# A decoder block with a mixture of experts: the experts' lists of tokens hold 64 bytes per entry in place of 4

## The chip, the core and the metric

The kernel runs on one core of a Trainium2 chip. The metric is the device time of one execution in microseconds (us). TensorE does the matrix products, VectorE and ScalarE work on elements, GpSimd does small work and issues the indirect transfers, and SyncE issues most of the plain ones. All transfers, of whichever engine, run on the core's 16 DMA engines.

## What is computed

One block over 1024 tokens of width 1024: two kinds of attention beside one another (the mixer), then a layer of 32 experts of which each token takes 4, then a gated input. What matters here is how tokens reach the experts:

```python
logits = xn @ w_router + b_router
top_vals, top_idx = lax.top_k(logits, 4)          # 4 of 32 experts for each of 1024 tokens
gates = softmax(top_vals)
# the tokens of each expert, gathered in rows:
h = xf[row_tok] @ w1[e] + b1[e]
y = swiglu(h) @ w2[e] + b2[e]
out[row_tok] += y * gate
```

## The kernel before, in words

The program has three phases, each with one instruction stream per engine that is written out by hand, and a barrier of all engines between two phases.

**The mixer** (`phase_mixer`) does the projections and both attentions, and at its end the output projection, tile by tile of 128 tokens (t = 0 to 7). For each tile TensorE does the projection in two halves (`m_proj` and `m_score` on L735), VectorE adds the block's input, which SyncE loads again into `m_kT` for each tile (L359, L975), ScalarE and VectorE normalise the sum, TensorE computes the router's logits (L756), and VectorE picks the four largest and the place of the token in the list of each expert (`lists_i`, L1002).

**The lists** lie in memory outside the core: `scratch_lists` has 1024 places for each of 32 experts and 256 more, one number each. SyncE clears it while the third pair of heads is at work (L331); it clears the 23 parts of the experts' result `scratch_y` in the same queue (L295). GpSimd then scatters the token numbers, four indirect transfers of 128 entries for each tile (L619), each behind VectorE's `lists_i` of that tile. When the last tile is routed, VectorE makes the table of passes, and SyncE issues the loads of the first expert's weights (L80, four chunks of 1 MB), still in the mixer's block. At the block's end each engine drains and waits for the others (L94, and the barrier at L2176).

**The experts** (`phase_experts`) run in passes of up to 224 tokens. At the start SyncE loads the biases (`e_y`, L1229) and waits until the four first chunks have landed (L1233), after which ScalarE may split them into a high part (L1413) and VectorE into a low part (L1549). ScalarE's queue there holds two such splits, one of the biases, two more splits, a copy of biases, and then the copy of the turned x (L1418). GpSimd fetches the pass's part of the list (`e_rows_i`, L1713) and gathers the tokens' rows by it (`e_x_rows`, L1722); TensorE turns the rows (L1262). In each pass GpSimd does this for the pass after, when TensorE has freed the row buffer.

**The finish** gathers the experts' rows back, adds them and does the gated input. It does not touch the lists.

Of the kernel before, what the change touches and what calls it, by code (L numbers as in the profile page):

```python
# [6 lines left out]
F32 = mybir.dt.float32  # L7
F32R = mybir.dt.float32r
I32 = mybir.dt.int32
# [7 lines left out]
P = 128  # L17
D = 1024
T = 1024
KD = D // P  # L20
NT = T // P
# [8 lines left out]
E_ = 32  # L30
TOPK = 4
# [7 lines left out]
Y_ROWS = -(-NPASS * BR // (4 * P)) * 4 * P  # L39
# [28 lines left out]


EARLY = 4  # L70


def load_chunk(sp, dram, e, to, c):
# [10 lines left out]
def phase_mixer(nc, dram, g, sem):  # L84
# [9 lines left out]
    with ExitStack() as ctx:  # L94
# [6 lines left out]
        def s(name):  # L101
            return sem(f"m_{name}")
# [39 lines left out]
        zero_rows = sb("zero_rows", [P, (E_ * T + 2 * P) // P], I32)  # L142
        w_r = sb("w_r", [P, KD, E_])
# [4 lines left out]
        tokens = g["tokens"]  # L148
# [18 lines left out]
        lists_i = g["lists_i"]  # L167
# [4 lines left out]
        pass_start = g["pass_start"]  # L172
# [86 lines left out]
        def _(sp):  # L259
# [66 lines left out]
            for u in range(1, NU):  # L326
                if u == N_DIFF - 1:
                    load_negc(N_DIFF)
                if u == 2:
                    sp.wait_ge(s("zeros"), 2)  # L330
                    sp.dma_start(dram["lists"].rearrange("(p n) a -> p (n a)", p=P), zero_rows[:, :]).then_inc(s("lists_zero"), 16)  # L331
                    sp.dma_start(w_r[:, :, :], dram["w_router"][0].rearrange("(k p) n -> p k n", p=P)).then_inc(s("w_r"), 16)
                    sp.dma_start(b_r[:, :], dram["b_router"][0].partition_broadcast(P)).then_inc(s("w_r"), 16)
                    sp.dma_start(g_moe[:, :], dram["g_moe"][0].partition_broadcast(P)).then_inc(s("w_r"), 16)
                    sp.dma_start(earlier[:, :], dram["c_before"]).then_inc(s("w_r"), 16)
                    sp.dma_start(tokens[:, :], dram["c_tokens"]).then_inc(s("w_r"), 16)
                for group in range(3 * u + 3, min(3 * u + 6, 3 * NU)):
                    load_w(group)
                    if group == 3 * u + 3 and u >= N_DIFF:
                        load_negc(u + 1)  # L340
                    clear_rows(group - 6)
# [218 lines left out]
        @block.gpsimd  # L560
        def _(pool):
            nc.gpsimd.memset(g["minus_half"][:, :], -0.5).then_inc(s("half"), 1)
            nc.gpsimd.memset(zeros[:, :], 0.0).then_inc(s("zeros"), 1)
            nc.gpsimd.memset(zero_rows[:, :], 0).then_inc(s("zeros"), 1)
            nc.gpsimd.iota(experts_i[:, :], pattern=[[1, E_]], base=0, channel_multiplier=0).then_inc(s("iota"), 1)
            nc.gpsimd.iota(place_no_i[:, :], pattern=[[1, 1]], base=0, channel_multiplier=1).then_inc(s("iota"), 1)
            nc.gpsimd.memset(ones[:, :], 1.0).then_inc(s("iota"), 1)
            nc.gpsimd.memset(wf_raw[:, :, :], 0.0).then_inc(s("zeros"), 1)
            pool.wait_ge(s("half"), 1)
            for t in range(NT):  # L570
                pool.wait_ge(s("mean"), t + 1)
                nc.gpsimd.tensor_tensor(rstd[:, t:t + 1], rstd[:, t:t + 1], g["minus_half"][:, 0:1], ALU.pow).then_inc(s("rstd"), 1)

            def cos_part(i):
                u, n, h = pieces[i]
                at = slice(h * HALF, (h + 1) * HALF)
                pool.wait_ge(s("evicted"), i + 1)
                if u >= 2:
                    pool.wait_ge(s("score0"), (u - 1) * NT)
                    pool.wait_ge(s("score1"), (u - 1) * NT)  # L580
                nc.gpsimd.tensor_tensor((qT, kT)[n][u % 2][:, at], half_raw[through_raw.index(i) % 2][:, :], cos[:, at],
                                        ALU.mult).then_inc(s("cos_part"), 1)

            def diagonal(b):
                u, st = divmod(b, NT)
                pool.wait_ge(s(f"negc{u % 2}"), 32 * ((u - N_DIFF) // 2) + 32)
                for m in range(2):
                    pool.wait_ge(s(f"max{m}"), b - 1)
                    ins = nc.gpsimd.tensor_tensor(negc_d[b % 2][m][:, :], negc[u % 2][m][:, st * P:(st + 1) * P],
                                                  mask[:, T - P:T], ALU.add)  # L590
                ins.then_inc(s("negc_d"), 1)

            pool.wait_ge(s("sin"), 2)
            for i in range(4):
                cos_part(i)
            for n in range(LAST_STEP):
                if n >= 3 and n - 3 < NG and is_diff(n - 3):
                    b = n - 3
                    pool.wait_ge(s("o_mean"), b + 1)
                    nc.gpsimd.tensor_tensor(o_ss[:, b % 4:b % 4 + 1], o_ss[:, b % 4:b % 4 + 1], g["minus_half"][:, 0:1],  # L600
                                            ALU.pow).then_inc(s("o_rstd"), 1)
                i = piece_ends(n)
                if i is not None and i in roped:
                    cos_part(i)
                if n + 1 < NG and not is_diff(n + 1):
                    diagonal(n + 1)
                if 0 <= n - OUT < NT:
                    t = n - OUT
                    pool.wait_ge(s("h_mean"), t + 1)
                    nc.gpsimd.tensor_tensor(h_rstd[:, t % 2:t % 2 + 1], h_rstd[:, t % 2:t % 2 + 1], g["minus_half"][:, 0:1],  # L610
                                            ALU.pow).then_inc(s("h_rstd"), 1)
                if 0 <= n - OUT - 3 < NT:
                    t = n - OUT - 3
                    if t == 0:
                        pool.wait_ge(s("lists_zero"), 16)
                        pool.wait_ge(s("w_r"), 80)
                    pool.wait_ge(s("lists"), t + 1)
                    for k in range(TOPK):
                        nc.gpsimd.indirect_dma_start(  # L619
                            out=dram["lists"], out_offset=bass.IndirectOffsetOnAxis(ap=lists_i[:, t, k:k + 1], axis=0),  # L620
                            in_=tokens[:, t:t + 1], in_offset=None).then_inc(s("scattered"), 16)

        @block.tensor
        def _(pe):
# [529 lines left out]
def phase_experts(nc, dram, g, sem, free):  # L1154

    with ExitStack() as ctx:
        def sb(name, shape, dt=F32):
            return ctx.enter_context(nc.sbuf_tensor(f"e_{name}", shape, dt))
# [15 lines left out]
        PB = 2  # L1174
# [5 lines left out]
        sel = sb("sel", [P, P], F32R)  # L1180
        b1_cols = sb("b1_cols", [P, NF, 2, E_])
        b1_e = sb("b1_e", [P, NF, 2, 1])
        rows_i = [sb(f"rows_i{b}", [P, 1], I32) for b in range(PB)]
        x_rows = sb("x_rows", [P, PB, D])
        xT = sb("xT", [P, KD, 2, BR], F32R)
        part = [sb(f"part{n}", [P, 2, BR]) for n in range(2)]
# [8 lines left out]
        y = sb("y", [P, PB, D])  # L1195
# [929 lines left out]
def constants():  # L2125

    k = np.arange(P)
    ident = np.eye(P, dtype=np.float32)
    mask = np.zeros((P, T), np.float32)
    mask[:, T - P:][k[None, :] > k[:, None]] = NEG  # L2130
    inv = np.zeros((P, 1), np.float32)
    rot = np.zeros((P, P), np.float32)
    half = ROT // 2
    for h in range(0, P, HD):
        for n in range(half):
            f = np.float32(500000.0) ** np.float32(-2.0 * n / ROT)
            inv[h + n] = inv[h + half + n] = f
            rot[h + half + n, h + n] = -1.0
            rot[h + n, h + half + n] = 1.0
    before = (k[:, None] < k[None, :]).astype(np.float32)  # L2140
    tokens = (np.arange(NT)[None, :] * P + k[:, None]).astype(np.int32)
    return {"c_ident": ident, "c_mask": mask, "c_inv_freq": inv, "c_rot": rot, "c_before": before,
            "c_tokens": tokens}


def build(nc, dram, out):
    for name, shape, dt in (("negc", (N_FOX, T), F32), ("mix", (KD, P, T), F32), ("h1", (T, D), F32), ("hn", (T, D), F32),
                            ("lists", (E_ * T + 2 * P, 1), I32), ("y", (Y_ROWS, D), F32)):
        dram[name] = nc.dram_tensor(f"scratch_{name}", shape, dt, kind="Internal").ap()
    with ExitStack() as ctx:  # L2150
        sems = {}
# [13 lines left out]
        def sb(name, shape, dt=F32):  # L2165
            return ctx.enter_context(nc.sbuf_tensor(name, shape, dt))
# [3 lines left out]
             "table": sb("table", [1, 3 * NPASS + 1], I32)}  # L2170
        with ExitStack() as routing:
            for name, shape, dt in (("onehot", [P, NT, TOPK, E_], F32), ("place", [P, NT, TOPK], F32), ("first", [P, NT, TOPK], F32),
                                    ("pass_start", [P, E_], F32), ("tokens", [P, NT], I32), ("lists_i", [P, NT, TOPK], I32)):
                g[name] = routing.enter_context(nc.sbuf_tensor(name, shape, dt))
            phase_mixer(nc, dram, g, sem)
            nc.all_engine_barrier()  # L2176
            phase_experts(nc, dram, g, sem, free)
# [32 lines left out]
```

## Time and profile before

| what | us |
|---|---|
| median of 3 runs | 2620.97 |
| lowest and highest | 2616.98 and 2627.48 |
| the profiled execution | 2626.09 |
| its span in the profile | 2624.4 |
| TensorE busy in the span | 2444.4 |
| VectorE busy | 1687.3 |
| ScalarE busy | 1370.7 |
| GpSimd busy | 287.7 |

The span runs from the first to the last instruction of the profiled execution; 1.7 us of its time lie around it. Busy time of TensorE is that of pipelined matrix products and no measure of its peak. An idle time is read with its releaser, that is, with what ended it. The time of a transfer from its issue to its landing is that from the issuing instruction to the semaphore's full count.

### The profile page before, as it was taken

The numbers are of one execution on the slowest core, as the hardware profiler recorded it, in microseconds if no ns is written. First come the engines' busy times: TensorE is split into PE (matmuls) and PEld (weight loads), VectorE is DVE, ScalarE is ACT, GpSimd is POOL, SyncE is SP. The second block draws the span as 40 slices with busy tenths as digits, with TensorE's granted clock in tenths as the row PEclk, the third lists the DMA queues.
The fourth block names the chain that finished last, engine by engine and source line by source line (L and its number), as shares of the span: only waits on it lengthen the run. The fifth ranks groups of instructions, "written<-read, shape, count | busy, mean of one in ns | idle before, by whom it ended". The sixth has DMA issues, their size and how long they took to land. (4 is left out here: it accounts for less than half of the span.)

```text
span 2624.4 us, 38731 instructions
## 1 busy us (share of the span) xinstructions
PE 2444.4 (93%) x12202; PEld 1974.1 (75%) x12203; DVE 1687.3 (64%) x2611; ACT 1370.7 (52%) x1843; POOL 287.7 (11%) x359
## 2 busy tenths in 40 slices
PE   6899999998974999999999999999999999999598
PEld 5566677776863777879887878789788998897476
DVE  6465553344355787776777776776667667766386
ACT  3344444444213566655656656665556555656342
POOL 1111111010141000000000000000000000000144
PEclk9999999998976999999999999999999999999799
DMA  4054434415738999876969966986769666768943
GB/s 125 9 183 145 144 98 145 137 38 181 194 70 235 321 359 346 315 250 214 354 219 348 328 244 222 348 291 220 264 216 347 220 217 225 252 220 306 342 156 125
DMA packets 331655, 588.51 MB, mean 224 GB/s; under 512 B 17496, under 2 KB 106072, under 8 KB 331520
## 3 DMA queue, kind: packets, MB, share of 16 engines
q1 hardware_dynamic: 306016, 506.53, 55.9%
q0 software_dynamic: 16192, 47.11, 5.7%
q10 hardware_dynamic: 9376, 33.95, 3.8%
q8 instruction: 41, 0.67, 0.1%
q14 instruction: 30, 0.25, 0.0%
HBM read 500.98 MB, written 86.56 MB: 224 GB/s over the span
## 5 line engine op out<-in xcount | busy, mean ns | idle before, releaser
L1549 DVE TENSOR_TENSOR e_lo<-raw,e_hi 128x2048 fp32r<-128x2048 f32 x346 | 791.0, 2287 | 191.9 <-ACT e_hi L1413 188.8
L1413 ACT ACTIVATE e_hi<-raw 128x2048 fp32r<-128x2048 f32 x346 | 657.8, 1911 | 203.9 <-PE e_prod L1351 91.3
L1311 PE MATMUL e_prod<-e_xT,e_hi 128*128 128x448 f32 x1456 | 486.5, 385 | 1.7 <-ACT e_y L1440 1.7
L1313 PE MATMUL e_prod<-e_xT,e_lo 128*128 128x224 f32 x1664 | 410.6, 267 | 0.0
L1289 PE MATMUL e_prod<-e_hi,e_xT 128*128 128x512 f32 x1216 | 396.1, 397 | 0.0
L1313 PEld LDWEIGHTS e_prod<-e_xT,e_lo 128*128 128x128 f32 x1664 | 326.8, 196 | 6.0 <-issue 2.1
L1311 PEld LDWEIGHTS e_prod<-e_xT,e_hi 128*128 128x128 f32 x1456 | 283.5, 195 | 22.0 <-ACT e_y L1440 5.0
L1289 PEld LDWEIGHTS e_prod<-e_hi,e_xT 128*128 128x128 f32 x1216 | 230.0, 189 | 54.4 <-issue 1.9
L1289 PE MATMUL e_prod<-e_lo,e_xT 128*128 128x512 f32 x608 | 241.4, 397 | 0.0
L1351 PE MATMUL e_prod<-e_hi,e_act_hi 128*128 128x512 f32 x568 | 229.8, 405 | 0.0
L1351 PE MATMUL e_prod<-e_lo,e_act_hi 128*128 128x512 f32 x568 | 224.1, 395 | 0.0
L1351 PE MATMUL e_prod<-e_hi,e_act_lo 128*128 128x512 f32 x568 | 224.1, 395 | 0.0
L1722 POOL DMA_INDIRECT e_x_rows<-scratch_hn,e_rows_i x66 | 64.8, 983 | 1318.6 <-PE e_turned L1262 1295.9
L1649 DVE TENSOR_TENSOR e_h<-e_prod,e_part 128x448 f32<-128x448 f32 x104 | 64.5, 621 | 145.4 <-ACT e_part L1481 145.4
L637 PE MATMUL m_proj<-m_x_hi,m_w_hi 128*128 128x512 f32 x344 | 142.8, 415 | 0.1
L637 PE MATMUL m_proj<-m_x_lo,m_w_hi 128*128 128x512 f32 x344 | 137.6, 400 | 0.0
L637 PE MATMUL m_proj<-m_x_hi,m_w_lo 128*128 128x512 f32 x344 | 137.4, 399 | 0.0
L1329 PE MATMUL e_prod<-raw,e_act_whole 128*128 128x512 f32 x304 | 136.7, 592 | 0.0
L1289 PEld LDWEIGHTS e_prod<-e_lo,e_xT 128*128 128x128 f32 x608 | 115.1, 189 | 28.5
L1351 PEld LDWEIGHTS e_prod<-e_hi,e_act_lo 128*128 128x128 f32 x568 | 107.1, 189 | 25.2
L433 ACT ACTIVATE raw<-m_turned 128x128 f32<-128x128 f32 (+7 forms) x96 | 62.3, 649 | 121.6 <-PE m_turned L690 121.6
L1351 PEld LDWEIGHTS e_prod<-e_hi,e_act_hi 128*128 128x128 f32 x568 | 107.1, 189 | 23.2
(341 smaller groups left out, 3856.2 us busy)
## 6 DMA issues: line engine op xcount, KB each, us to landing
raw<-in_w_e_dram SPq DMA_DIRECT2D x388, 1024.0 KB, 9.7
scratch_y<-m_zeros SPq DMA_DIRECT2D x23, 2048.0 KB, 10.5
scratch_y<-e_y ACTq DMA_DIRECT2D x32, 512.0 KB, 8.2
m_w_raw<-in_w_in_dram SPq DMA_DIRECT2D x24, 512.0 KB, 4.4
scratch_y<-e_y ACTq DMA_DIRECT2D x13, 384.0 KB, 9.5
raw<-in_x_dram SPq DMA_DIRECT2D x8, 512.0 KB, 4.0
m_w_raw<-in_w_out_dram SPq DMA_DIRECT2D x8, 512.0 KB, 4.8
m_kT<-in_x_dram SPq DMA_DIRECT2D x8, 512.0 KB, 5.7
```

Of the source, the lines that this page charges most:

```text
L433: nc.scalar.activation(probT[b % 2][m][:, 0:k, :], turned[:, 0:k, :], ACT.Copy).then_inc(s("probT"), 1)
L637: ins = nc.tensor.matmul(out, w[group % 2][:, k, :], x[:, k, h * HALF:(h + 1) * HALF], start=k == 0 and j == 0, stop=k == KD - 1 and j == 2)
L1289: ins = nc.tensor.matmul(out, xT[:, half * KH + k, v, 0:P], w[:, k, :], start=False, stop=half == 1 and k == KH - 1 and i == 2)
L1311: nc.tensor.matmul(out[:, :, 0:BR], w_hi[:, k, cols], xT[:, kk, :, :], start=kk == 0, stop=False)
L1313: ins = nc.tensor.matmul(out[:, 1, 0:BR], w_lo[:, k, cols], xT[:, kk, 0, :], start=False, stop=False)
L1329: ins = nc.tensor.matmul(prod[j][:, 0, :], act_whole[:, k, :], raw[c % RAW][:, k, :], start=False, stop=k == KH - 1)
L1351: ins = nc.tensor.matmul(prod[j][:, b, :], a[:, half * KH + k, b * P:(b + 1) * P], w[:, k, :], start=half == 0 and k == 0 and i == 0, stop ...
L1413: nc.scalar.activation(hi[c % (AHEAD + 1)][:, :, :], raw[c % RAW][:, :, :], ACT.Copy).then_inc(s("hi"), 1)
L1549: nc.vector.tensor_tensor(lo[slot][:, :, :], raw[c % RAW][:, :, :], hi[slot][:, :, :].bitcast(F32), ALU.subtract).then_inc(s("lo"), 1)
L1649: nc.vector.tensor_tensor(h[f % 2][:, :, :], prod[f % 3][:, :, 0:BR], part[f % 2][:, :, :], ALU.add).then_inc(s("h"), 1)
L1722: nc.gpsimd.indirect_dma_start(out=x_rows[0:m, b, :], out_offset=None, in_=dram["hn"], in_offset=bass.IndirectOffsetOnAxis(ap=rows_i[b][0: ...
```

## The change

Each entry of a list becomes 16 equal numbers, 64 bytes, in place of one of 4 bytes. The scatter's source `tokens` holds each token number 16 times, so that the scatter writes 64 bytes per entry; the fetch reads 64 bytes per entry, and the gather takes the first number of each. The lists grow from 129 KB to 2064 KB, and the lists of two experts next to each other lie 64 KB apart in place of 4 KB. The clear has the form of a clear of `scratch_y`: 2048 pieces of 1032 bytes, read 16 times from the same zeros. The instructions of every engine stand in the same order as before; only the shapes of the clear, the tokens' load, the scatters and the fetches differ.

```diff
+LINE = 16
@@ SyncE, mixer, u == 2
-sp.dma_start(dram["lists"].rearrange("(p n) a -> p (n a)", p=P), zero_rows[:, :]).then_inc(s("lists_zero"), 16)
+sp.dma_start(dram["lists"].rearrange("(p n) a -> p (n a)", p=P).rearrange("p (a n) -> p a n", a=LINE),
+             zero_rows[:, :].unsqueeze(1).broadcast_to([P, LINE, (E_ * T + 2 * P) // P])).then_inc(s("lists_zero"), 16)
...
-sp.dma_start(tokens[:, :], dram["c_tokens"]).then_inc(s("w_r"), 16)
+sp.dma_start(tokens[:, :, :], dram["c_tokens"]).then_inc(s("w_r"), 16)
@@ GpSimd, mixer
 nc.gpsimd.indirect_dma_start(
     out=dram["lists"], out_offset=bass.IndirectOffsetOnAxis(ap=lists_i[:, t, k:k + 1], axis=0),
-    in_=tokens[:, t:t + 1], in_offset=None).then_inc(s("scattered"), 16)
+    in_=tokens[:, t, :], in_offset=None).then_inc(s("scattered"), 16)
@@ experts
-rows_i = [sb(f"rows_i{b}", [P, 1], I32) for b in range(PB)]
+rows_i = [sb(f"rows_i{b}", [P, LINE], I32) for b in range(PB)]
@@ constants and buffers
-"c_tokens": tokens
+"c_tokens": np.repeat(tokens[:, :, None], LINE, axis=2)
-("lists", (E_ * T + 2 * P, 1), I32)
+("lists", (E_ * T + 2 * P, LINE), I32)
-("tokens", [P, NT], I32)
+("tokens", [P, NT, LINE], I32)
```

## Rows read from the trace of the kernel before

**Rows 1.** The page's group of the gather: busy us, mean ns | idle us before.

```profile
L1722 POOL DMA_INDIRECT e_x_rows<-scratch_hn,e_rows_i x66 | 64.8, 983 | 1318.6 <-PE e_turned L1262 1295.9
```

**Rows 2.** Stretches: length, busy PE PEld DVE ACT POOL, clock granted, DMA share, GB/s.

```profile
690.00:700.00 10.00, 10.00 (x60) 8.59 (x58) 5.79 (x23) 3.39 (x6) 2.00 (x3) 1.00 0.66 230
700.00:740.00 40.00, 38.73 (x212) 32.20 (x210) 16.08 (x51) 7.34 (x14) 14.39 (x13) 1.00 0.94 137
792.00:804.00 12.00, 0.00 (x0) 0.00 (x0) 0.00 (x0) 0.00 (x0) 0.00 (x0) 0.50 0.83 68
804.00:812.00 8.00, 0.00 (x0) 0.00 (x0) 3.36 (x5) 0.00 (x0) 1.15 (x2) 0.50 1.05 390
```

**Rows 3.** Line 619, scatters at 748, at 772 and the last two: ns, landings.

```profile
DMA to landing us min/median/max: 4.1/4.1/4.1
...
L619 POOL DMA_INDIRECT scratch_lists<-tokens,lists_i x1: 952/952/952, 771.7 to 771.7; - x1
...
DMA to landing us min/median/max: 9.4/9.4/9.4
...
L619 POOL DMA_INDIRECT scratch_lists<-tokens,lists_i x2: 954/956/958, 786.4 to 787.6; - x2
...
DMA to landing us min/median/max: 14.6/14.7/14.7
```

**Rows 4.** Line 94, the drains at the mixer's end: ns, and when started.

```profile
L94 POOLq DRAIN  x1: 22323/22323/22323, 781.3 to 781.3; - x1
...
L94 SPq DRAIN  x1: 130/130/130, 793.5 to 793.5; - x1
```

**Rows 5.** Line 359, the reloads of x issued at 692.5 and at 725.8 us.

```profile
DMA to landing us min/median/max: 4.7/4.7/4.7
...
DMA to landing us min/median/max: 14.4/14.4/14.4
```

**Rows 6.** VectorE and TensorE in order of time: start, us, instruction, idle before.

```profile
740.30 0.69 DVE L975 TENSOR_TENSOR raw<-m_proj,m_kT 128x512 f32<-128x512 f32 x1 [7.10 <-DMA m_kT<-in_x_dram]
...
709.97 1.87 PE L756 MATMUL m_proj<-m_w_r,m_mix 128*128 128x32 f32 x16
...
712.95 0.48 PE L735 MATMUL m_proj<-m_x_hi,m_w_hi 128*128 128x512 f32 x1
...
741.05 2.66 PE L756 MATMUL m_proj<-m_w_r,m_mix 128*128 128x32 f32 x16 [1.74 <-DVE raw L975]
...
745.97 0.78 PE L735 MATMUL m_proj<-m_x_hi,m_w_hi 128*128 128x512 f32 x1
...
753.01 0.40 PE L735 MATMUL m_score<-m_x_hi,m_w_hi 128*128 128x512 f32 x1
...
758.61 1.87 PE L756 MATMUL m_proj<-m_w_r,m_mix 128*128 128x32 f32 x16
```

**Rows 7.** A stretch, columns as in rows 2: the low clock.

```profile
741.00:749.00 8.00, 7.95 (x35) 7.37 (x36) 5.18 (x21) 2.45 (x5) 1.30 (x2) 0.57 0.57 109
```

**Rows 8.** DMA queues from 787 to 790 us: packets, MB, share of 16 engines.

```profile
q0 software_dynamic: 64, 0.00, 1.6%
```

**Rows 9.** SyncE in order of time after the clear, and landings of line 295.

```profile
162.78 0.43 SPq L336 DMA_DIRECT2D tokens<-in_c_tokens_dram  x1
...
180.39 0.38 SPq L279 DMA_DIRECT2D m_w_raw<-in_w_in_dram  x1
...
DMA to landing us min/median/max: 9.3/10.8/13.1
```

**Rows 10.** The passage to the experts in order of time.

```profile
790.41 3.03 SPq L80 DMA_DIRECT2D raw<-in_w_e_dram  x4
...
815.18 3.71 ACT L1413 ACTIVATE e_hi<-raw 128x2048 fp32r<-128x2048 f32 x2 [38.59 <-SPq L1233]
...
822.12 1.97 PE L1262 MATMUL e_turned<-ident,e_x_rows 128*128 128x128 f32 x8
...
826.44 1.02 ACT L1418 ACTIVATE e_xT<-e_turned 128x1024 fp32r<-128x1024 f32 x1 [0.40 <-issue]
```

More of the change, by code:

```diff
@@ L2142, in constants @@
     return {"c_ident": ident, "c_mask": mask, "c_inv_freq": inv, "c_rot": rot, "c_before": before,
-            "c_tokens": tokens}
+            "c_tokens": np.repeat(tokens[:, :, None], LINE, axis=2)}
 def build(nc, dram, out):
     for name, shape, dt in (("negc", (N_FOX, T), F32), ("mix", (KD, P, T), F32), ("h1", (T, D), F32), ("hn", (T, D), F32),
-                            ("lists", (E_ * T + 2 * P, 1), I32), ("y", (Y_ROWS, D), F32)):
+                            ("lists", (E_ * T + 2 * P, LINE), I32), ("y", (Y_ROWS, D), F32)):
         dram[name] = nc.dram_tensor(f"scratch_{name}", shape, dt, kind="Internal").ap()
@@ L2172, in build @@
             for name, shape, dt in (("onehot", [P, NT, TOPK, E_], F32), ("place", [P, NT, TOPK], F32), ("first", [P, NT, TOPK], F32),
-                                    ("pass_start", [P, E_], F32), ("tokens", [P, NT], I32), ("lists_i", [P, NT, TOPK], I32)):
+                                    ("pass_start", [P, E_], F32), ("tokens", [P, NT, LINE], I32), ("lists_i", [P, NT, TOPK], I32)):
                 g[name] = routing.enter_context(nc.sbuf_tensor(name, shape, dt))
```

## The prediction

> **What bounds the kernel now.** I read the span and the groups first. From some 830 us of the span's 2624.4 us to near its end runs the loop over the experts. In that loop the two operations that touch the changed lists are far off the path: GpSimd stood idle 1295.9 us in all ahead of its 66 row gathers because TensorE had not yet freed the buffer [rows 1]. Fetching 64 bytes in place of 4 per entry there is hidden, so the loop only moves in time as a whole. What the change can win or lose lies in the last tiles of the mixer and at the passage to the experts, and I read these by stretches, by DMA landings and in order of time.
>
> The stretches show something odd [rows 2]. From 690 to 700 us the DMA engines moved 230 GB/s at a busy share of 0.66. From 700 to 740 us, with scatters of the lists in flight, they were busier (0.94) and moved 137. From 792 to 804 us, with nothing to do but load the first expert's weights, they were 0.83 busy and moved 68. From 804 to 812 us the same loads ran at 390. Something holds up other transfers, and it ends at about 803 us. What ends there is the scatter: the last of the 32 was issued at 787.6 us and landed 14.7 us later, at 802.3; one that followed a pause landed in 4.1 us [rows 3]. GpSimd's drain at the end of the mixer's block ran from 781.3 us for 22.3 us, to 803.6; SyncE's own had ended at 793.6 [rows 4]. So the barrier between mixer and experts waits for the scatter's landing.
>
> The same is seen in the mixer. The reload of x for a tile took 4.7 us to land when issued at 692.5 us, before the first scatter and 14.4 us when issued among scatters, at 725.8 [rows 5]. It is waited for: VectorE stood 7.10 us until 740.30, and TensorE 1.74 us behind it [rows 6], after which the granted clock was 0.57 of full speed from 741 to 749 us against 1.00 from 700 to 740 [rows 2, 7].
>
> **Why it is the small writes.** In the 3 us from 787 to 790 us the scatter's 64 packets took 1.6% of 16 engines [rows 8], 0.016 x 16 x 3 = 0.8 us of engine time, yet they landed over 14 us after their issue. The wait is behind the engines, where the data is written. It is not the number of pieces either: a clear of y writes 2048 pieces of 1 KB and lands in 9.3 to 13.1 us [rows 9], while a scatter writes 128 pieces of 4 bytes and several of them block other transfers for 12 us. What is left is their size (4 bytes, up to 16 of them into the same 64) or their addresses (32 lists 4 KB apart). No row shows a write of 64 bytes, so its price is bounded from two sides: it costs as much as a 4-byte one and nothing changes (gain 0), or it no longer queues and lands in the 4.1 us of the undisturbed scatter. I take the latter: every write in this trace that is at least as large as a piece of y behaves like its bytes, and a 64-byte entry shares its 64 bytes with no other, if the buffer starts at a multiple of 64.
>
> The Trainium skill has rules for both sides. "DMA: Bandwidth & Descriptors", section Specifications, puts the limit for read-modify-write in the DMA engine at 512 bytes; by it 64 bytes are as bad as 4, which is the first rival below. "Collectives: The Full Stack", Rules for kernel authors, asks for buffers aligned to 32 bytes to prevent a hardware read-modify-write; by it 64 bytes are whole, and the sum below holds. The packets' small engine time agrees better with the second; no row here decides.
>
> **The change, part by part.**
> 1. The mixer's tail. The reload issued at 725.8 us would land 4.7 us later, at 730.5, before TensorE needs it. Then TensorE's 1.74 us of idle time goes, and with it, I expect, the low clock behind it. Router and transposes took 745.97 - 741.05 = 4.92 us there, and 712.95 - 709.97 = 2.98 two tiles before: 1.94 us. The half projection behind them took 753.01 - 745.97 = 7.04 us, and the next one 758.61 - 753.01 = 5.60: 1.44 us [rows 6]. Together **5.1 us**. If the clock falls anyhow, only the 1.74 remain.
> 2. The passage. In the 12 us from 792 to 804 us the weight loads moved 12 x 68 = 0.82 MB, which at 390 GB/s takes 2.1 us: **9.9 us** [rows 2]. The barrier comes earlier by the same amount: SyncE reaches it at 793.6 and GpSimd, with its last scatter landing 4.1 us after 787.6, at about 793, in place of 803.6 [rows 3, 4]. So the bias loads, the list fetch and the gather move with the weights. What starts the experts is ScalarE's split of the first weights at 815.18 us, behind the loads issued from 790.41, and its in-order queue up to the copy of x at 826.44, which waited 0.40 us; TensorE had turned x by 822.12 + 1.97 = 824.1 [rows 10]. The gather thus has 2 us to spare, and widening the fetch costs nothing up to that.
> 3. Clearing the lists, 2 MB in place of 129 KB. It becomes one more clear of y: 2048 pieces in some 10 us. SyncE has issued the small loads behind it by 163.2 us and then stands until 180.39 for the next weight load [rows 9]. The 17 us of slack take it; priced **0**, at most 10 us if that cover went.
> 4. The tokens' load (64 KB for 4 KB) stands in the same slack. GpSimd still issues 32 scatters of 128 rows at 0.95 us each [rows 3], and 66 fetches; their descriptors are as many as before: **0**.
>
> Sum: 5.1 + 9.9 = 15.0 us. The profiled execution took 2626.1 us, 5.1 over the median of 2621.0. Taken from its own time that gives 2611.1; from the median, **2606 us**, 0.57% less. A measurement of this kernel tells about 0.5% (13 us) from no change, so the forecast is only just on the faster side.
>
> **The rivals.**
> - *The write stays slow.* What is paid is the write below some limit larger than 64 bytes. For it: no row shows 64-byte writes; against: small engine time. Then stalls, drain and loads stay, and the time is 2621 us.
> - *Half of it.* The landing falls from 14.7 to some 8 us. The drain then ends near 797 us and the loads are blocked some 5 of 12 us; the reload lands at about 8 us and TensorE's stall is gone or not. The gain is 5 to 11 us: about 2613 us.
> - *Slower: spread addresses.* The lists are now 64 KB apart, and the 128 writes of a scatter go to 128 places of 64 bytes where some 32 neighbourhoods shared them before. If the price is per place and not per small write, a scatter lands more slowly. The last 12 are issued from 771.7 and land from 781.1 to 802.3 us, 1.9 us each by the first and last landing [rows 3]. The time is longer by 13 us as soon as they take 1.6 times that, and at twice the price the drain ends 21 us later, with the reloads late in two or three more tiles at some 2 us each: about 2647 us. For it: even now the scatters back up. Against: pieces at 2048 places (the clear) do not.
>
> **How the numbers follow.** Full gain, 0.62: 2606 us; 2609 if the clock falls anyhow (1.7 + 9.9 us), 2604 if the loads run through the whole 12 us; with some 4 us of spread between medians (the runs shown lie 10.5 us apart) 2600 to 2613. The others: half 0.12; stays slow 0.16; slower 0.10. The range from 2598 to 2624 leaves out the slower case and little else. Faster by over 0.5%: some four fifths of the full case and a little of the half, 0.52. Slower: 0.10. Within 0.5%: the rest, 0.38.
>
> **What would show it.** Right: scatters landing in 4 to 6 us throughout, the reload of the fourth tile in about 5 us, no VectorE wait on it, no low clock from 741 us, GpSimd's drain ending with SyncE's, over 350 GB/s as soon as the first weights start, and ScalarE's first split some 15 us earlier than 815 us. Wrong: landings still over 10 us; or short landings with the first split as late as before, which would put the block elsewhere; or SyncE's weight load at 180 us later, which would mean that the clearing is not covered.

## The result and the profile after

The changed kernel took 2600.28 us (median of 4 runs, 2595.51 to 2600.99), the kernel before 2621.99 in the same comparison. The ratio is 0.9907, with a 95% interval of 0.9891 to 0.9924, so the gain is 24 us (20 to 29) where 15 were forecast; the two medians lie 21.7 us apart. Most of the forecast's steps came as described. One term was missing, about 13 us, and it has nothing to do with lists.

Lines of the changed kernel lie 2 below those of before. The first view is by stretches, with the columns of [rows 2].

```profile
690.00:700.00 10.00, 10.00 (x60) 8.63 (x59) 4.46 (x21) 3.40 (x6) 0.94 (x2) 1.00 0.53 178
700.00:740.00 40.00, 39.39 (x216) 33.02 (x215) 19.20 (x55) 7.35 (x14) 15.48 (x14) 1.00 0.46 152
788.00:792.00 4.00, 0.00 (x0) 0.00 (x0) 1.49 (x1) 0.00 (x0) 0.79 (x2) 0.50 0.94 351
792.00:796.00 4.00, 0.00 (x0) 0.00 (x0) 1.87 (x5) 0.00 (x0) 0.36 (x1) 0.50 1.06 383
741.00:749.00 8.00, 8.00 (x49) 6.93 (x49) 5.42 (x21) 2.45 (x5) 2.70 (x3) 1.00 0.42 132
```

From 700 to 740 us the DMA engines are 0.46 busy where they were 0.94 [rows 2], and they move more. The first weights run at 351 GB/s from their start, where 12 us at 68 GB/s came first. The clock from 741 to 749 us is 1.00 where it was 0.57 [rows 7].

Next come all 32 scatters of the changed kernel and then the reload of x issued at 727.2 us, both with their landings, and the drains at the mixer's end.

```profile
L621 POOL DMA_INDIRECT scratch_lists<-tokens,lists_i x32: 954/959/2007, 699.7 to 783.8; - x32
...
DMA to landing us min/median/max: 2.1/2.1/6.7
```

```profile
L361 SPq DMA_DIRECT2D m_kT<-in_x_dram x1: 345/345/345, 727.2 to 727.2; - x1
...
DMA to landing us min/median/max: 4.8/4.8/4.8
```

```profile
L95 POOLq DRAIN  x1: 10002/10002/10002, 777.5 to 777.5; - x1
...
L95 SPq DRAIN  x1: 128/128/128, 789.0 to 789.0; - x1
```

The median landing is 2.1 us, and the reload takes 4.8 us where it took 14.4 [rows 3, 5]. GpSimd's drain takes 10.0 us in place of 22.3 and ends at 787.5, ahead of SyncE's own [rows 4].

In order of time, VectorE and TensorE at the mixer's tail:

```profile
735.13 0.69 DVE L977 TENSOR_TENSOR raw<-m_proj,m_kT 128x512 f32<-128x512 f32 x1 [0.54 <-PE m_proj L737]
```

```profile
740.54 1.87 PE L758 MATMUL m_proj<-m_w_r,m_mix 128*128 128x32 f32 x16
...
754.80 1.87 PE L758 MATMUL m_proj<-m_w_r,m_mix 128*128 128x32 f32 x16
```

And the passage to the experts:

```profile
786.59 2.31 SPq L81 DMA_DIRECT2D raw<-in_w_e_dram  x4
791.16 1.20 POOL L1715 DMA_DIRECT2D e_rows_i<-scratch_lists  x2 [6.38 <-issue]
...
800.33 3.71 ACT L1415 ACTIVATE e_hi<-raw 128x2048 fp32r<-128x2048 f32 x2 [27.54 <-SPq L1235]
...
807.26 1.97 PE L1264 MATMUL e_turned<-ident,e_x_rows 128*128 128x128 f32 x8
811.59 1.02 ACT L1420 ACTIVATE e_xT<-e_turned 128x1024 fp32r<-128x1024 f32 x1 [0.41 <-issue]
...
817.37 0.63 PE L1291 MATMUL e_prod<-e_hi,e_xT 128*128 128x512 f32 x1
```

VectorE's wait of 7.10 us for the reload [rows 6] has become 0.54 us for TensorE. ScalarE's first split starts at 800.33 where it started at 815.18 [rows 10]. The first expert product starts 14.87 us earlier than before, where it stood at 832.24. The list's fetch (L1715) follows 7.34 us behind the last scatter; before it came 18.05 us behind it:

```profile
787.63 0.95 POOL L619 DMA_INDIRECT scratch_lists<-tokens,lists_i  x1 [0.30 <-issue]
805.68 1.19 POOL L1713 DMA_DIRECT2D e_rows_i<-scratch_lists  x2 [17.09 <-issue]
```

The surprise stands behind it. I take the loop from the first expert product to SyncE's first load for the finish (L1748, after L1750). This is one stretch each of before and of after, with TensorE's busy time and number of products first, then those of the other engines:

```profile
832.24:2452.94 1620.70, 1596.91 (x7900) 1323.19 (x7898) 1173.06 (x1370) 982.27 (x1102) 96.79 (x125) 1.00 0.78 277
```

```profile
817.37:2425.05 1607.68, 1585.80 (x7900) 1319.49 (x7898) 1172.87 (x1370) 982.76 (x1102) 97.93 (x125) 1.00 0.79 279
```

The same 7900 products take 11.1 us less of TensorE, at the same clock, while VectorE and ScalarE are as busy as before; the loop is 13.0 us shorter. The groups of products (busy us, mean ns) show that it comes in small pieces, before and after:

```profile
L1311 PE MATMUL e_prod<-e_xT,e_hi 128*128 128x448 f32 x1456 | 486.5, 385 | 1.7 <-ACT e_y L1440 1.7
...
L1351 PE MATMUL e_prod<-e_hi,e_act_hi 128*128 128x512 f32 x568 | 229.8, 405 | 0.0
```

```profile
L1313 PE MATMUL e_prod<-e_xT,e_hi 128*128 128x448 f32 x1456 | 481.3, 382 | 1.6 <-ACT e_y L1442 1.5
...
L1353 PE MATMUL e_prod<-e_hi,e_act_hi 128*128 128x512 f32 x568 | 227.5, 400 | 0.0
```

Of the span's 25.9 us, then, 14.9 lie ahead of the experts and 13.0 in their loop; the finish took 2.0 us more (171.5 to 173.5 us; it varied from 169.8 to 174.5 over all the runs below).

### The profile page after: what moved, and what is told of

It is laid out like the page before. It is cut to its first block and busy times, and to the rows that moved or that the text cites. A ratio compares the mean times of both kernels' runs of the same rounds, so it can differ in the third digit from the quotient of the medians.

```text
span 2598.5 us, 38731 instructions
## 1 busy us (share of the span) xinstructions
PE 2432.6 (94%) x12202; PEld 1968.1 (76%) x12203; DVE 1687.4 (65%) x2611; ACT 1371.5 (53%) x1843; POOL 288.5 (11%) x359
## 5 line engine op out<-in xcount | busy, mean ns | idle before, releaser
L1313 PE MATMUL e_prod<-e_xT,e_hi 128*128 128x448 f32 x1456 | 481.3, 382 | 1.6 <-ACT e_y L1442 1.5
```

The source lines that it names most:

```text
L1313: nc.tensor.matmul(out[:, :, 0:BR], w_hi[:, k, cols], xT[:, kk, :, :], start=kk == 0, stop=False)
```

## The experiments

Two things were to be explained: the loop, and what made the old writes slow. Four measures serve for all runs. *Gap* is from the start of the last scatter to the fetch of the list, *lead* from the first scatter to the first expert product, *loop* as above, and the ratio is against the kernel before on the same chip, with its 95% interval. *Moved* is how many bytes further the rows' tiles (`e_x_rows`, `e_xT`, the activations, `e_y`) lie from the weights' tiles (`e_hi`, `e_lo`) in each partition of the core's memory than they did before. An entry of "4 in 64" is 4 bytes written, with 64 from one entry to the next. Gap, lead and loop are those of the one profiled execution of each run, and single executions differ by some us (that of e10 is 3.3 us faster than the median of its run). The gap has a floor: in the changed kernel the barrier waits for SyncE, so a gap near 7.4 says only that the scatter no longer comes last. The last three scatters of e13 land after 3.8 to 4.0 us and those of the change after 2.1, with gaps of 7.45 and 7.34.

| run | moved | entry; lists apart | gap | lead | loop | ratio |
|---|---|---|---|---|---|---|
| before | 0 | 4 in 4; 4 KB | 18.05 | 133.9 | 1620.7 | 1 |
| the change | 64 | 64 in 64; 64 KB | 7.34 | 117.7 | 1607.7 | 0.9907 (0.9891, 0.9924) |
| e1 | 64 | as before | 18.35 | 133.8 | 1608.2 | 0.9958 (0.9942, 0.9973) |
| e2 | 0 | as the change | 7.31 | 117.2 | 1619.0 | 0.9940 (0.9927, 0.9953) |
| e3 | 64 | as the change | 7.44 | 117.2 | 1611.7 | 0.9887 (0.9873, 0.9902) |
| e4 | 64 | 4 in 64; 64 KB | 7.31 | 117.3 | 1609.2 | 0.9919 (0.9905, 0.9934) |
| e5 | 0 | 32 in 32; 32 KB | 7.38 | 117.4 | 1617.5 | 0.9935 (0.9911, 0.9959) |
| e6 | 0 | 16 in 16; 16 KB | 7.37 | 117.1 | 1618.1 | 0.9943 (0.9922, 0.9965) |
| e7 | 0 | as before | 17.83 | 133.5 | 1620.7 | 1.0001 (0.9990, 1.0013) |
| e8 | -32 | as before | 17.85 | 129.5 | 1617.4 | 1.0010 (0.9997, 1.0022) |
| e9 | 32 | as before | 18.47 | 133.6 | 1617.5 | 0.9997 (0.9987, 1.0007) |
| e10 | 64 | as before | 18.52 | 133.0 | 1605.6 | 0.9970 (0.9957, 0.9982) |
| e11 | 0 | 8 in 8; 8 KB | 7.45 | 117.9 | 1617.2 | 0.9952 (0.9935, 0.9969) |
| e12 | 64 | 4 in 4; 64 KB | 7.56 | 118.1 | 1607.8 | 0.9916 (0.9899, 0.9932) |
| e13 | 64 | 4 in 4; 4160 bytes | 7.45 | 118.4 | 1609.6 | 0.9920 (0.9889, 0.9950) |
| e14 | 64 | 4 in 4; 8 KB | 38.90 | 160.7 | 1610.5 | 1.0084 (1.0056, 1.0112) |
| e15 | 0 | as before, other place | 20.10 | 137.9 | 1619.8 | 1.0033 (1.0014, 1.0052) |
| e16 | 128 | as the change | 7.36 | 117.3 | 1613.1 | 0.9924 (0.9899, 0.9949) |
| e17 | 0 | 4 in 8; 8 KB | 7.33 | 118.7 | 1617.9 | 0.9955 (0.9939, 0.9970) |
| e18 | 64 | 4 in 4; 4160 bytes | 8.81 | 119.5 | 1609.5 | 0.9925 (0.9912, 0.9939) |

### The loop: addresses or the fetch

The wider `tokens` and `rows_i` push the experts' tiles along in the core's memory: the first `e_hi` from byte 72768 of a partition to 73248, `e_xT` from 157376 to 157920. That is 480 bytes for the weights' tiles and 544 for the rows' tiles.

**e1**, the kernel before with room alone:

```diff
-rows_i = [sb(f"rows_i{b}", [P, 1], I32) for b in range(PB)]
+rows_i = [sb(f"rows_i{b}", [P, 16], I32) for b in range(PB)]
...
+("tokens_room", [P, 15 * NT], I32)
```

> The kernel before, with room alone added: an unused tile beside the token numbers and row-number tiles of 16 columns of which one is used, so that the experts' tiles lie at the SBUF addresses that they have in the changed kernel (480 to 544 bytes further per partition). Lists, scatter and fetch stay 4 bytes wide. Theory A (the 13 us of the experts' loop come from where its SBUF tiles lie): the loop, from the first expert matmul to the loads issued ahead behind it, takes about 1608 us in place of 1621, the first expert matmul stays at 831 to 832 us, the last scatter writes still take about 14 us, and the time is about 9 to 13 us shorter, a ratio of 0.995 to 0.997. Theory B (the loop gains from its fetch of 64-byte rows) and theory C (from where the buffers lie in DRAM): no change, a ratio of 0.999 to 1.001 and a loop of 1621 us.

**e2**, the changed kernel with the experts' tiles at their old addresses:

```diff
-("tokens", [P, NT, LINE], I32)
+("tokens_room", [P, NT], I32)
...
+tokens = sb("tokens", [P, NT, LINE], I32)
...
 wide = sb("wide", [P, NT * TOPK, E_])
+rows_i = [sb(f"rows_i{b}", [P, LINE], I32) for b in range(PB)]
```

> The changed kernel, with the experts' tiles put back at the SBUF addresses that they had before: the token numbers become a tile of the mixer, and the wide row-number tiles move behind the experts' other tiles. Lists, scatter and fetch stay 64 bytes wide. Theory A (the addresses of the loop's tiles): the gain ahead of the experts stays, about 15 us, and the loop goes back to about 1621 us; ratio about 0.994 to 0.995. Theories B (the fetch) and C (the place in DRAM): the whole gain stays, a loop of about 1608 us and a ratio of about 0.991. In all of them the first expert matmul starts at about 817 us.

**e3**, the changed kernel that fetches 4 bytes of each entry:

```diff
-pool.dma_start(rows_i[b][0:m, :], dram["lists"][ds(start + b * P, m), :]) ...
+pool.dma_start(rows_i[b][0:m, 0:1], dram["lists"][ds(start + b * P, m), 0:1], ...) ...
```

> The changed kernel, which fetches one number of 4 bytes of each 64-byte line in place of all 16; the scatter still writes 64 bytes and all tiles stay where they are. Theory B (the loop gains from its fetch of whole lines): the loop goes back to about 1621 us, and the time is 0.994 to 0.995 of the kernel before. Theories A (SBUF addresses) and C (place in DRAM): the loop stays at about 1608 us, and the ratio at about 0.991.

The loops of e1 and e2, as stretches:

```profile
834.50:2442.73 1608.23, 1586.48 (x7900) 1320.19 (x7898) 1173.08 (x1370) 982.21 (x1102) 97.78 (x125) 1.00 0.79 279
```

```profile
816.83:2435.85 1619.02, 1596.38 (x7900) 1323.68 (x7898) 1173.29 (x1370) 983.07 (x1102) 96.83 (x125) 1.00 0.78 277
```

Addresses alone give the kernel before the short loop and the 1586 us of TensorE; taking them back gives the changed kernel the long one. The fetch's width does not matter: e3's loop stays near the change's, and its ratio is if anything lower. Theory A holds, and B and C fall.

### Which address: five runs

**e7**, all experts' tiles 512 bytes further; **e8**, the weights' tiles alone 32 further; **e9** and **e10**, the rows' tiles alone 32 and 64 further; **e16**, the changed kernel with the rows' tiles another 64 further. In all of them the edit is an unused tile; in e8 one `rows_i` also moves behind the other tiles.

```diff
 # e7 and e8, ahead of hi
+room = sb("room", [P, 128])
+room = sb("room", [P, 8])
 # e9, e10 and e16, behind rows_i
+room = sb("room", [P, 8])
+room = sb("room", [P, 16])
+room = sb("room", [P, 16])
```

> The kernel before with an unused tile of 512 bytes ahead of the experts' tiles: all of them lie 512 bytes further, a multiple of 64, and everything else stays. Theory A32: nothing changes, the loop stays at 1619 to 1621 us and the ratio at 0.999 to 1.001. Rival A480 (the distance, not the remainder, counts): the loop falls to 1608 to 1611 us and the ratio to 0.995 to 0.996.

> The kernel before with an unused tile of 32 bytes ahead of the experts' tiles, and one row-number tile moved behind the others: the split weights and the bias tiles lie 32 bytes further, the tokens' rows, their turned copy and the activations where they were. If the weights' place alone counts, the loop falls to 1608 to 1611 us and the ratio to 0.995 to 0.996; if that of the other operands counts, nothing changes, 1619 to 1621 us; if each has its share, in between, about 1614 us and 0.997 to 0.998.

> The kernel before with an unused tile of 32 bytes behind the experts' weight tiles: the tokens' rows, their turned copy, the activations and the results lie 32 bytes further, the weight tiles where they were. Theory R (what counts for the loop is how far the rows' tiles lie from the weights' tiles; runs so far: 0 bytes more in four kernels with loops of 1617 to 1621 us, 64 more in the changed kernel with 1608): a loop that differs from 1621 us, by the change's 64 bytes halved about 1614 us. Rival D (only the distance from the start of the memory, 480 bytes further, helps): a loop of 1617 to 1621 us and a ratio of 0.998 to 1.001.

> As the run with 32 bytes, with 64: the rows' tiles lie 64 bytes further from the weights' tiles than before, as in the changed kernel, and the weights' tiles do not move. Theory R: the loop falls to 1608 to 1611 us, ratio 0.995 to 0.996. Rival D: 1617 to 1621 us, ratio 0.998 to 1.001.

> The changed kernel with the rows' tiles 64 bytes further still, 128 bytes more from the weights' tiles than before. Theory R1 (each step of 64 bytes is another case, and the best is not known): the loop is anywhere from 1600 to 1621 us. Rival R2 (a repeat after 128 bytes: 0 and 128 are alike): 1617 to 1621 us, ratio about 0.995. Rival R3 (once apart, no more is to be had): 1606 to 1611 us, ratio about 0.991.

The rule of the remainder over 64 (A32) fell at once: e5 and e6, told of below, have that remainder and long loops. The stretch of e10 has the short loop with the weights' tiles unmoved:

```profile
831.49:2437.09 1605.60, 1585.39 (x7900) 1319.26 (x7898) 1173.03 (x1370) 983.40 (x1102) 97.40 (x125) 1.00 0.79 280
```

What the kernels with the short loop have in common is the distance between rows' and weights' tiles. Nine kernels with 64 bytes more have loops of 1605.6 to 1611.7 us, eight with 0 have 1617.2 to 1620.7, and -32 and 32 give 1617.4 and 1617.5, so half of the 64 bytes wins nothing, where half of the gain was expected of e9. With 128 (e16) the loop is 1613.1, but TensorE is busy for 1587.6 us in it, as in the nine (1585.4 to 1588.4), and by their ratios 64 and 128 can't be told apart; R2 falls. The distance fits better than the place: all tiles moved alike by 32 (e11), 96 (e6), 224 (e5) or 512 bytes (e7) give the long loop, and the short one comes with the weights' tiles unmoved (e10) or 480 further (e1). Only a run with all tiles moved alike by 64 or 544 bytes, the shifts that the rows' tiles have in the nine, is missing. e8 shows that groups can move apart: its products of `e_xT` with `e_hi` take 381 ns in the mean (385 before), those with `e_lo` 269 (267 before), and nothing is won. (Its lead is 4 us shorter than before, in one execution; that was not followed up.) Why the products depend on the distance no run here shows. Whether 64 is the best of all distances was not tried.

### The writes: how large, how near

**e4**, **e5**, **e6** and **e11** change the entry, **e12** to **e14** the distance of the lists, **e15** the place of the old buffer, **e17** writes 4 bytes of 8.

```diff
 # e4; e17 is the same with LINE = 2
-out=dram["lists"], out_offset=...
-in_=tokens[:, t, :]
+out=dram["lists"].rearrange("n (a b) -> (n a) b", b=1), out_offset=...
+in_=tokens[:, t, 0:1]
...
-nc.vector.tensor_copy(lists_i[:, t, :], row_no[:, :]) ...
+nc.vector.tensor_scalar(lists_i[:, t, :], row_no[:, :], float(LINE), None, ALU.mult) ...
```

> The changed kernel with its entries 64 bytes apart, of which the scatter writes only the first number, 4 bytes. The list indices are multiplied by 16, and everything else stays. Theory S (the scatter of before was slow because its small writes fell into 64 bytes that others wrote too): the writes land in 2 to 4 us as in the changed kernel, the first expert matmul starts at about 817 us, and the ratio is about 0.991. Rival W (writes of 4 bytes are slow by themselves): the last writes land in 10 to 15 us, the first expert matmul starts at 825 to 832 us, and only the loop's gain is left, a ratio of 0.995 to 0.997.

```diff
 # e5, e6 and e11
-LINE = 16
+LINE = 8
+LINE = 4
+LINE = 2
```

> The changed kernel with 8 numbers, 32 bytes, per entry in place of 16; the experts' tiles lie 224 bytes behind their places of before. Theory S, in the form that two writes hurt each other only within 32 bytes or less: the scatter lands in 2 to 4 us, the first expert matmul starts at about 817 us. Rival S64 (the unit is 64 bytes): the last writes take 8 to 15 us to land, the first expert matmul starts at 825 to 833 us. For the loop: theory A32 (what counts is that the experts' tiles begin 32 bytes off a multiple of 64) expects about 1608 to 1611 us, since 224 leaves 32 over 64; rival A480 (only a shift as far as that of the changed kernel helps) expects 1619 to 1621 us.

> The changed kernel with 4 numbers, 16 bytes, per entry; the experts' tiles lie 96 bytes behind their places of before. Unit of 32 bytes or more: the last writes land slowly, 5 to 15 us, and the first expert matmul starts at 821 to 833 us. Unit of 16 bytes or less: 2 to 4 us and about 817 us. For the loop: theory A32 expects about 1608 to 1611 us, since 96 leaves 32 over 64; A480 expects 1619 to 1621 us.

> The changed kernel with 2 numbers, 8 bytes, per entry; all experts' tiles 32 bytes behind their places of before. Theory S (neighbours in a small unit hurt each other, the unit being 16 bytes or less since entries of 16 bytes were written as fast as those of 64): if the unit is 16 bytes, or if it is a matter of how many entries share a line, the last writes land in 4 to 15 us and the fetch starts 9 to 18 us behind the last scatter; if it is 8 bytes or less, they land in 2 to 3 us and the fetch starts 7.4 us behind it. Theory R for the loop: the distance between the tiles is that of before, 1617 to 1621 us.

All four gaps are 7.3 to 7.5 us and all four leads 117.1 to 117.9. A written size of 4 bytes is not enough to make the writes slow (e4), nor is sharing 64 bytes (e6, e11). But in these four the lists lie further apart as well. In e6 the landings are 8.3 us at most, early, and 2.1 at the end; the traces of e4, e5 and e11 show no landings of the scatters. Then the lists were set apart, with 4-byte entries side by side as before:

```diff
 # e12; e13 and e14 have 1040 and 2048 numbers in place of LINE * T
-scalar_tensor_tensor(row_no[:, :], top_f[t % 2][:, 0:TOPK], float(T), place[:, t, :], ...)
+scalar_tensor_tensor(row_no[:, :], top_f[t % 2][:, 0:TOPK], float(LINE * T), place[:, t, :], ...)
 # and the same in the table of passes and its bounds; scatter as in e4, fetch of 4-byte entries
```

> The changed kernel with entries of 4 bytes side by side again, and only the lists of different experts further apart, 64 KB in place of 4 KB. Theory S (writes hurt their neighbours within an expert's list): slow as before, the last writes land in about 14 us and the fetch starts about 18 us behind the last scatter; the loop stays at about 1608 us, ratio about 0.997. Rival P (the distance of 4 KB between the lists made the writes slow): the last writes land in 2 to 4 us, the fetch starts 7.4 us behind the last scatter, ratio about 0.991.

> The changed kernel with entries of 4 bytes side by side and the lists of two experts 4160 bytes apart, 64 more than before, in a region of 133 KB. Theory M (lists that lie exactly 4096 bytes apart hit the same place of some unit of the memory, and 64 bytes more take them apart): the last writes land in 2 to 4 us, the fetch starts 7.4 us behind the last scatter, ratio about 0.991. Rival N (all writes fall into a region of some 128 KB, whatever the distance within it): slow, the fetch starts about 18 us behind the last scatter, ratio about 0.996 to 0.997.

> The same with the lists 8192 bytes apart, a region of 256 KB. Theory N, and M if its distance is 4096 bytes alone: fast or much faster, the fetch starts 7.4 to 10 us behind the last scatter, ratio 0.991 to 0.993, as with entries of 8 bytes. Theory M with 8192 as bad as 4096: slow, 18 us and 0.996 to 0.997; entries of 8 bytes would then have been fast for their size.

```diff
 # e15, ahead of ("lists", ...)
+("pad", ((E_ * T + 2 * P) * 15, 1), I32),
```

> The kernel before with 1.98 MB of unused room ahead of the lists in DRAM, so that the lists of before lie at another address, and y where it lies in the changed kernel. Theories M and N: nothing changes, the last writes take about 14 us, the fetch starts 18 us behind the last scatter, ratio 0.999 to 1.001. Rival L (the place of the small buffer was bad): fast writes, the first expert matmul at about 817 us, ratio 0.994 to 0.995.

> The changed kernel with entries 8 bytes apart and lists 8192 bytes apart, of which the scatter writes only 4 bytes. If the size of a write decides (4 bytes are slow where lists lie 4 or 8 KB apart, 8 bytes are not): slow, the fetch starts 18 to 39 us behind the last scatter, ratio 1.000 to 1.009 with a loop of 1617 to 1621 us. If the spacing of entries decides (two entries in the same 8 bytes): fast, the fetch starts 7.5 us behind it, ratio about 0.995.

The last scatter and the fetch of e12:

```profile
784.31 0.96 POOL L621 DMA_INDIRECT scratch_lists<-tokens,lists_i  x1 [0.30 <-issue]
791.87 1.19 POOL L1715 DMA_DIRECT2D e_rows_i<-scratch_lists  x2 [6.60 <-issue]
```

The 32 scatters of e13, with lists 64 bytes further apart than before and entries of before, those of e17, and the drain and the fetch of e14:

```profile
L622 POOL DMA_INDIRECT scratch_lists<-tokens,lists_i x32: 954/959/2002, 695.1 to 778.7; - x32
...
DMA to landing us min/median/max: 2.1/3.3/6.9
```

```profile
L621 POOL DMA_INDIRECT scratch_lists<-tokens,lists_i x32: 953/961/2002, 699.1 to 783.3; - x32
...
DMA to landing us min/median/max: 3.3/6.4/14.5
```

```profile
L96 POOLq DRAIN  x1: 43177/43177/43177, 787.8 to 787.8; - x1
```

```profile
794.16 0.96 POOL L622 DMA_INDIRECT scratch_lists<-tokens,lists_i  x1 [0.30 <-issue]
833.06 1.19 POOL L1716 DMA_DIRECT2D e_rows_i<-scratch_lists  x2 [37.94 <-issue]
```

Rival P won in e12: the same writes, just as close to their neighbours, are fast when lists lie 64 KB apart. In e13, 64 bytes more between lists are enough, in a region hardly larger (theory M against N). At 8 KB the same writes back up for 38.9 us, more than anything expected, and a region of twice the size does not help: N falls. M holds in that the exact distance decides, with 8192 worse than 4096. As a rule of equal remainders it does not hold, since 64 KB is a multiple of both and fast. The buffer's place is not the cause (e15: slow as before, and a little slower). So it is addresses: entries of 4 bytes side by side in lists exactly 4 or 8 KB apart. Spacing has a part as well: 8 KB apart and 8 bytes from entry to entry (e17, 4 bytes written) the gap is 7.3 us. That is not the end of slow writes: the first five scatters of e17 land after 9.6 to 14.5 us (10.3 to 14.9 in the kernel before), and only the later ones faster, the last two after 3.6 to 3.8. Which address bits meet in which unit of the memory is open.

The Trainium skill, "DMA: Bandwidth & Descriptors", section Latency and other measured facts, tells that tiles in device memory whose rows lie a large power of two apart (2 MiB and more) are copied at a lower rate, and that some KB more between rows cure it where 192 bytes do not. The runs agree in kind; here 64 bytes more were enough (gap 18.05 to 7.45 us) and 64 KB, a power of two too, did no harm.

### Both addresses and nothing else

**e18** is the kernel before with two distances changed by 64 bytes each:

```diff
+PITCH = 1040
 # lists, zero_rows, row numbers, table: PITCH in place of T
...
 rows_i = [sb(f"rows_i{b}", [P, 1], I32) for b in range(PB)]
+room = sb("room", [P, 16])
```

> The kernel before with two addresses changed and nothing else: the experts' lists lie 4160 bytes apart in place of 4096, and the rows' tiles 64 bytes further from the weights' tiles. Entries stay 4 bytes. If these two are all of the gain: the fetch starts 7.5 us behind the last scatter, the first expert matmul at about 817 us, the loop takes 1606 to 1611 us, ratio about 0.991. If the wide entries have a share of their own: the fetch starts 10 to 18 us behind it, ratio 0.993 to 0.996.

```profile
818.28:2427.80 1609.52, 1586.95 (x7900) 1321.07 (x7898) 1172.62 (x1370) 983.17 (x1102) 97.59 (x125) 1.00 0.79 279
```

The ratio is 0.9925 (0.9912 to 0.9939), which cannot be told from the change's 0.9907 (0.9891 to 0.9924). The loop is short and the lead 119.5 us. The gap is 8.81 and not 7.5, in one execution; e13, with the same lists, had 7.45. A share of the wide entries is at most small: the leads of e13 and e18 are 0.7 and 1.8 us longer than the change's 117.7. No run beat the changed kernel by more than its interval.

## Why the prediction was right and wrong

By the ratio, the 2620.97 us of before become 2596.6, just below the range's 2598. The part that the forecast was about can be read by itself in e2, which has the change without the moved tiles: its ratio of 0.9940 gives 2605.2 us (2601.8 to 2608.7), where 2606 was forecast. What took the time out of the range is the loop.

- **The mixer's tail, 5.1 us: confirmed.** The router of the tile at 758.61 us [rows 6] now starts at 754.80, though this execution was 1.36 us later at the first scatter: 5.2 us. Reload, VectorE's wait and clock did what was named.
- **The passage, 9.9 us: confirmed, a little small.** From that router to the first expert product it was 73.6 us and is 62.6: 11.1. The loads were held up for nearly the whole 12 us, which the prediction had as its upper case. The barrier now waits for SyncE, and the copy of x still waits only for ScalarE's queue (0.41 us).
- **The clear, 0: confirmed.** From its issue to the weight load that SyncE stood for were 25.9 us, and are 27.5; kernels with the small clear had 26.0 and 27.7 (e10, e1), with the large one 26.0 and 27.1 (e14, e3).
- **"So the loop only moves in time as a whole": this is the step that failed.** Its argument, that fetch and gather are hidden, was right (e3), and from it I concluded that nothing in the loop changes. But two tiles had grown, and the tiles behind them moved: 13.0 us of 1620.7, a term that the sum did not have. It brings 15.0 to 28.0; less the finish's 2.0 that is 26.0, against the span's 25.9. The diff showed the new shapes; their effect on addresses could have been worked out, its price not, from any row of before.
- **"Why it is the small writes": right that the wait lies behind the engines, wrong in what it took of the two that were left.** In the trace of before no packet of the scatters' queue runs between 790 and 804 us, and the last scatter lands at 802.3: its packets were through long before. The prediction named size or addresses and took the size. e12 and e13 show addresses. That the landings became short all the same (2.1 us, below the 4.1 assumed) is luck: the change spreads the lists in the same step as it widens the entries.
- **Of the two rules of the Trainium skill**, that of "DMA: Bandwidth & Descriptors", section Specifications (512 bytes), as the prediction read it, would have kept 64 bytes slow: they land in 2.1 us, and the measurement decides. The 32 bytes of "Collectives: The Full Stack", section Rules for kernel authors, read as a border for entries, are none here either: entries of 16 and 8 bytes have gaps of 7.4 and 7.5 us.
- **The rivals.** That the write stays slow fell, and half of it too: the last writes land after 2.1 us, not 8. So did the slower one: to spread the addresses is what helps. But e14 shows how near its mechanism was: other distances can double the price, 38.9 us for 18.05.

## What to carry to other kernels

When a change widens a tile, list every tile behind it in the core's memory: here 64 bytes between the operands of TensorE's products changed the length of a loop that it bounds by 0.8%, and one unused tile tests it. Where scattered writes land late though the engines hardly work, change the distance of their targets before their size; here writes into lists exactly 4096 or 8192 bytes apart backed up, and 64 bytes more between the lists cured it. And test an unplanned gain like a loss: half of this one came from a part that the change was not about (e1, e2).

## What the runs showed of the hardware that was not expected

- The distance of TensorE's two operands in the core's memory: 1585 to 1588 us busy with 64 or 128 bytes more, 1595 to 1599 with -32, 0 or 32, for the same 7900 products at a clock of 1.00, in the loops of all twenty kernels.
- Scattered 4-byte writes into 32 lists: gaps of 18.1, 7.5, 38.9 and 7.6 us for lists 4096, 4160, 8192 and 65536 bytes apart. While they back up, other transfers wait though the engines look busy: 68 GB/s at a share of 0.83, and 390 GB/s after the last landing [rows 2].
